# A new order for the last norms of a hybrid decoder block: sums inside the gates, a 1/rms buffer per tile, final norms on three engines

## The diff under test

VectorE's final norms move behind all adds, and only tile 3 and six chunks of tile 2 stay on VectorE. The others are done in two steps: GpSimd multiplies by 1/rms, ScalarE by the norm's weights. TensorE's sums of squares of tiles 0 and 1 move into the gate products of group 5, those of tile 2 into the last down product, those of tile 3 partly behind it; tile 3's sums get a bank of their own. Each tile has its own buffer for 1/rms. ScalarE takes three of tile 3's squares before 1/rms of tile 2. Tile 3 is stored chunk by chunk, and the order of the stores is new.

```diff
-    rst_before.update({("out", 0): ("ff", 2), ("out", 1): ("ff", 3), ("out", 2): ("out", 0), ("out", 3): ("out", 1)})
+    rst_before.update({("out", 0): ("ff", 2), ("out", 1): ("ff", 3), ("out", 2): ("xa", 3), ("out", 3): ("xa", 0)})
...
-        rst_of["out", m] = RX[:, m % 2, :]
+        rst_of["out", m] = (RX if m < 2 else RS)[:, m % 2, :]
...
-        return 6 if key[0] == "xa" else 0
+        return 6 if key[0] == "xa" else 1 if key == ("out", 3) else 0
+
+    def final_by_pool(m, c):
+
+        return m < 2 or (m == 2 and c >= 6)
... pe_ff, gate_up: between gate and up product of a column block
+                if gi == 5 and m >= 2 and ci == 1:
+                    for c in range(8):
+                        out_sum(m - 2, c)
... pe_ff, down
-                if gi == 5 and m == 3 and oc >= 2:
-                    out_sum(3, oc - 2)
+                if gi == 5 and m == 3:
+                    if oc == 3:
+                        for c in range(8):
+                            out_sum(2, c)
+                    if oc >= 4:
+                        out_sum(3, oc - 4)
... pe_ff
-                if gi == 5 and m >= 2:
-                    for c in range(8):
-                        out_sum(m - 2, c)
                 if before:
                     down(*before)
                 before = (gi, m)
-        for c in range(8):
-            out_sum(2, c)
         down(*before)
-        for c in (6, 7):
+        for c in range(4, 8):
             out_sum(3, c)
... act_ff
+        def gains(m, chunks):
+            for c in chunks:
+                act.wait_ge(*s_fin.at("rms", m, c))
+                act.activation(out=x_res[m][:, c, :], in_=x_res[m][:, c, :], func=AF.Copy, scale=gcol[:, 3, c:c + 1]).then_inc(*s_nrs.inc("gain", m, c))
+
         def silus(gi, m):
             for ci in range(groups[gi][1]):
+                if gi == 5 and m == 3:
+                    gains(0, ((0, 1), (2, 3, 4), (5, 6, 7))[ci])
+                if gi == 5 and m >= 2 and ci == 2:
+                    act_norm(act, ("out", m - 2), MT)
                 act.wait_ge(*s_gmm.at(gi, m, ci))
...
-                if gi == 5 and m >= 2:
-                    act_norm(act, ("out", m - 2), MT)
                 if gi == 5 and m:
                     squares(m - 1)
+        squares(3, range(3))
         act_norm(act, ("out", 2), MT)
-        squares(3)
+        squares(3, range(3, 8))
         act_norm(act, ("out", 3), MT)
+        gains(1, range(8))
+        gains(2, (6, 7))
... dve_ff
         def final(m):
             for c in range(8):
+                if final_by_pool(m, c):
+                    continue
...
-                if gi == 5 and m >= 2:
-                    final(m - 2)
                 if before:
                     adds(*before)
                 before = (gi, m)
+        adds(*before)
         final(2)
-        adds(*before)
         final(3)
... pool_ff
+        for m in range(4):
+            for c in range(8):
+                if final_by_pool(m, c):
+                    pool.wait_ge(*s_nrs.at("out", m))
+                    pool.wait_ge(*s_osq.at(m, c))
+                    pool.tensor_tensor(out=x_res[m][:, c, :], in0=x_res[m][:, c, :], in1=rst_of["out", m], op=ALU.mult).then_inc(*s_fin.inc("rms", m, c))
... sp_ff
-        for m in range(4):
-            for c in range(1, 8, 2):
+        def store(m, c):
+            if final_by_pool(m, c):
+                sp.wait_ge(*s_nrs.at("gain", m, c))
+            else:
                 sp.wait_ge(*s_mul.at("out", m, c))
-                sp.dma_start(out=outT_v[:, c - 1:c + 1, TILE[m] * MT:(TILE[m] + 1) * MT], in_=x_res[m][:, c - 1:c + 1, :]).then_inc(*t_out.dma(m, c))
+            lo = c if m == 3 else c - 1
+            sp.dma_start(out=outT_v[:, lo:c + 1, TILE[m] * MT:(TILE[m] + 1) * MT], in_=x_res[m][:, lo:c + 1, :]).then_inc(*t_out.dma(m, c))
+
+        for m, chunks in ((0, (1, 3, 5, 7)), (2, (1, 3, 5)), (1, (1, 3, 5, 7)), (2, (7,)), (3, range(8))):
+            for c in chunks:
+                store(m, c)
```

More of the change, by code:

```diff
@@ L474, in build @@
     t_out = sig("out_stored")
+    s_fin = s_xw
     banks = Banks()
@@ L1250, in silus, with squares @@
                 act.activation(out=sg[k % 2][:], in_=pb(1 + ci % 2), func=AF.Silu).then_inc(*s_sg.inc(gi, m, ci))
-        def squares(m):
+        def squares(m, chunks=range(8)):
             act.wait_ge(*s_umm.at(5, m, groups[5][1] - 1))
-            for oc in range(8):
+            for oc in chunks:
                 act.wait_ge(*s_xr3.at(5, m, oc))
```

## The computation

```python
def rmsnorm(x, g):
    xf = x.astype(jnp.float32)
    y = xf * lax.rsqrt(jnp.mean(xf * xf, axis=-1, keepdims=True) + EPS)
    return (y * g.astype(jnp.float32)).astype(x.dtype)
...
        hf = rmsnorm(x, norm_ffn_g[i])
        x = x + (jax.nn.silu(hf @ w_gate[i]) * (hf @ w_up[i])) @ w_down[i]
    return rmsnorm(x, norm_final_g)
```

## Baseline

| | |
|---|---|
| time, median of 3 runs | 1610.08 us (lowest 1608.88) |
| the profiled execution's own time | 1607.22 us |
| its span, slowest core (4) | 1605.7 us; all cores 1592.0 to 1605.7 |
| busy share of the span | TensorE 88%, VectorE 54%, ScalarE 37%, GpSimd 15% |
| mean granted clock of TensorE, core 4 | 0.957 |
| chain of waits, by engine | TensorE 62%, VectorE 13%, ScalarE 9%, issue 9%, DMA 5% |

### Its profile

The page is one execution under the profiler, slowest core; times in us unless marked ns, Lnnn a source line. Parts: engine busy times, 40 slices in busy tenths (PEclk is TensorE's granted clock), DMA queues, the critical chain, the costliest instruction groups (busy, mean ns, idle before and its releaser), DMA issues.

```text
span 1605.7 us, 23972 instructions; the slowest of 8 cores (1592.0 to 1605.7 us)
## 1 busy us (share of the span) xinstructions
PE 1409.0 (88%) x8390; PEld 660.7 (41%) x8390; DVE 865.2 (54%) x1216; ACT 596.7 (37%) x951; POOL 246.4 (15%) x170
## 2 busy tenths in 40 slices
PE   3898998989894779998977889989999999999974
PEld 1343444545453433343433334434444444444431
DVE  5155647888878726667572335544434434434445
ACT  2455555666764533232313344443111111111233
POOL 1343545353335110000000010000000000000000
PEclk8899999999997989999998999999999999999986
DMA  8811211110106968312195374005040312131013
GB/s 143 195 53 43 91 65 54 34 67 15 40 14 119 176 170 109 103 56 94 38 186 144 51 168 68 1 1 79 1 70 10 57 23 40 20 41 20 1 61 150
DMA packets 85684, 115.28 MB, mean 72 GB/s; under 512 B 8768, under 2 KB 55872, under 8 KB 83776
## 3 DMA queue, kind: packets, MB, share of 16 engines
q0 software_dynamic: 47856, 41.45, 18.7%
q1 hardware_dynamic: 36272, 71.37, 14.0%
q10 hardware_dynamic: 1440, 0.92, 0.2%
HBM read 129.49 MB, written 25.69 MB: 97 GB/s over the span
## 4 chain that ended last, share of the span: by engine, by line
PE 62%; DVE 13%; ACT 9%; issue 9%; DMA 5%; POOL 1%; DVEq 1%; ACTq 0%; SPq 0%; POOLq 0%
PE PS L71 62%; ACT L77 3%; DVE sb_RA L89 3%; DMA xr_s<-sb_xp 2%; DVE sb_R L86 2%; DVE sb_t L80 2%; DMA sb_RA<-xT_prev 2%; DVE sb_RX L80 2%; ACT sb_R L77 1%; DMA sb_R<-w_in 1%; DVE sb_RA L86 1%; ACT sb_RK L77 1%; DVE sb_Sst L80 1%; ACT sb_RB L77 1%; PE PS L74 1%
## 5 line engine op out<-in xcount | busy, mean ns | idle before, releaser
L71 PE MATMUL PS<-sb_R 128*128 128x512 bf16 (+2 forms) x2096 | 433.1, 357 | 28.5 <-DVE sb_R L86 9.4
L71 PEld LDWEIGHTS PS<-sb_R 128*128 128x128 bf16 x2096 | 184.1, 99 | 248.8 <-issue 60.1
L77 ACT ACTIVATE sb_sg<-PS 128x512 bf16<-128x512 f32 x88 | 52.5, 597 | 367.5 <-PE PS L71 364.4
L80 DVE TENSOR_TENSOR sb_aT<-PS,sb_sg 128x512 bf16<-128x512 f32 x88 | 60.8, 691 | 237.4 <-PE PS L71 231.2
L71 PE MATMUL PS<-sb_aT,sb_R 128*128 128x512 bf16 x704 | 165.1, 392 | 14.2 <-DVE sb_x_res L80 7.1
L71 PE MATMUL PS<-sb_RA 128*128 128x512 bf16 x592 | 146.6, 384 | 21.0 <-ACT sb_xbcT L77 7.8
L71 PE MATMUL PS<-sb_R,sb_Wob 128*128 128x512 bf16 x512 | 123.7, 396 | 13.3 <-ACT sb_R L77 12.1
L71 PEld LDWEIGHTS PS<-sb_aT,sb_R 128*128 128x128 bf16 x704 | 70.4, 100 | 103.6 <-issue 30.2
L71 PE MATMUL PS<-sb_R,sb_RA 128*128 128x512 bf16 x480 | 106.5, 379 | 1.0 <-DVE sb_R L86 0.9
L77 ACT ACT_TABLE_LOAD x69 | 88.5, 1283 | 27.6 <-PE PS L71 12.8
L80 DVE TENSOR_TENSOR sb_x_res<-sb_x_res,PS 128x512 f32<-128x512 f32 x112 | 75.8, 687 | 36.2 <-PE PS L71 36.0
(11 more groups left out here) (155 smaller groups left out, 1797.3 us busy)
## 6 DMA issues: line engine op xcount, KB each, us to landing
sb_RA<-xT_own SPq DMA_DIRECT2D x10, 1024.0 KB, 6.7
sb_RA<-xT_prev SPq DMA_DIRECT2D x8, 1024.0 KB, 8.9
sb_xp<-xT_own SPq DMA_DIRECT2D x24, 256.0 KB, 3.2
xr_s<-sb_xp SPq DMA_DIRECT2D x24, 256.0 KB, 3.2
hT_s<-sb_R SPq DMA_DIRECT2D x5, 1024.0 KB, 9.1
sb_R<-w_in POOLq DMA_DIRECT2D x9, 512.0 KB, 22.4
yT_s<-sb_ynT SPq DMA_DIRECT2D x16, 256.0 KB, 2.1
sb_R<-hT_s SPq DMA_DIRECT2D x4, 1024.0 KB, 9.3
```

The source lines that it names most:

```text
L71: return Quiet() if self.e is None else self.e.matmul(out=out, lhsT=lhsT, rhs=rhs, start=start, stop=stop)
L77: return Quiet() if self.e is None else self.e.activation(**kw)
L80: return Quiet() if self.e is None else self.e.tensor_tensor(**kw)
```

## Timing with the edit

Change in run time: -1.1%.

| | before | changed |
|---|---|---|
| ratio of the times, with 95% interval | 1 | 0.989 [0.9876, 0.9904] |
| in us, by that ratio of 1609.2 us | 1609.2 | 1591.5, so 17.7 us less (15.4 to 20.0) |
| profiled execution: time, span of its slowest core | 1607.22, 1605.7 (core 4) | 1590.35, 1588.8 (core 2) |
| busy share of the span, TensorE / VectorE / ScalarE / GpSimd | 88 / 54 / 37 / 15% | 88 / 54 / 38 / 17% |

The account below looks back on a forecast made before the run. The prediction took the last stage as bound by TensorE's order behind VectorE. From 1610 us it took 29.4 us of stops and slow products and added 6 us for a longer end: 1586 us, range 1580 to 1592.

Parts of the forecast that it names:

- What goes away up to the last down product: Last stage, TensorE behind VectorE's norms: 20.7 us of stops and 8.7 us of slow products removed, 29.4 us.
- The end gets longer: From the last down product to the span's end: about 13 us before, 19 us after, 6 more.
- That bytes hold the end: Behind ScalarE's last gain: 2.5 MB of stores at 378 GB/s at most, 6.6 us, and a good microsecond to land.
- SyncE's order keeps tile 3's stores back: At the end, SyncE's order keeps all of tile 3's stores behind ScalarE's ten gains, 6.4 us.
- GpSimd's products: Final norms on GpSimd: 1265 ns per product, tile 0's eight in 10 us, keeping ahead of ScalarE.
- The way to a slower kernel: GpSimd's float32 products take 5 us each, ScalarE waits in last gates and for tile 1: about 1625 us; over 2% slower 0.02.
- Silu late by half a microsecond: Last gates on ScalarE: added gains, norm and table loads delay silu about half a microsecond, hidden by the previous tile's down products.

## Afterwards

### Why the prediction was right in its mechanism and some microseconds too low

The main cause of the outcome: before, VectorE did the final norms of a tile ahead of the adds that free the PSUM banks of the next down products, so TensorE stood three times, for 7.08, 7.08 and 6.52 us (the third time for squares of tile 3, which need those adds too), and ran at 1.2 GHz for a while behind each stop. Moving the norms behind the adds takes that away. With only this move, and every norm still on VectorE, the kernel took 0.9904 [0.9863, 0.9944] of the time before; the whole change took 0.989 [0.9876, 0.9904]. In the last stage, measured on each core from the first add of tile 0 in the last group to the end, the move alone gains 16.6 us and the whole change 18.4 us.

The forecast of 1586 us, range 1580 to 1592, held by a narrow margin: measured were 1591.5 us (1589.2 to 1593.8), 17.7 us gained where 23.5 were forecast. One of its two large terms was right, the other too small by 4.5 us.

- **What goes away up to the last down product.** Forecast: 20.7 us of stops and 8.7 us of slow products, 29.4 us. Measured: 30.5 us on the slowest cores of the two profiles (77.0 against 46.5), 28.9 us in the mean of all cores (75.4 against 46.5). Right, and for the reason that it gave. The mean is lower because the slow products were read from the slowest core, where 15 of them took 6.2 us; on other cores they took as little as 4.75 us.
- **The end gets longer.** Forecast: from the last down product to the end 13 us before and 19 after, 6 more. Measured: 13.0 and 23.5 us, 10.5 more. This is the term that was mis-sized, and with it the time. The forecast let ScalarE's ten gains end, as they did (4.1 us for 1/rms of tile 3 behind the last product in place of 4.6, then 6.2 us of gains), and then had only 2.5 MB to store (ten chunks of 128x512 float32 are in fact 2.6 MB, 0.3 us more at its rate). It left out that the stores of tiles 1 and 2 had begun just 7 us earlier and were still queued: from the last gain to the end 13.2 us passed, where it had 6.6 and a good microsecond. Counted from the first of them it is 6.3 MB; the DMA engines were full from 1570 to 1586 us at 364 GB/s, against the 378 that the forecast took as a maximum. The Trainium skill, "DMA: Bandwidth & Descriptors", Specifications, gives an HBM limit of about 358 GB/s for each core; the windows here, 346 to 403 GB/s, lie around it.
- **That bytes hold the end.** Leaving out tile 1's 2.1 MB of stores, with every wait kept, shortened the end by 3.5 us, to 19.9 us, near the 19 that the forecast had. These bytes at 364 GB/s would be 5.8 us; the DMA engines then had gaps while ScalarE did its gains, so with that much less to store the gains hold the end again. With no gain on ScalarE at all and the same bytes the end stayed as it was (23.2 us). Sending tile 3's stores as soon as they are ready, rather than behind ScalarE's gains, gained nothing (0.9 us longer, which the scatter of the cores does not tell from no change). So the forecast's step that SyncE's order keeps tile 3's stores back was true as a fact of the program and worth nothing in time.
- **GpSimd's products.** Forecast at the 1265 ns of its squares, so that they keep ahead of ScalarE. Measured 1264 and 1273 ns, tile 0's eight in 9.9 us. The way to a slower kernel, products of 5 us, did not come.
- **Silu late by half a microsecond, hidden by down products.** TensorE had no wait there, as forecast.
- **The hand-over to GpSimd and ScalarE.** The forecast did not ask what it is worth by itself. It is worth nothing within about 1 us: with all norms back on VectorE in the new order the last stage took 69.8 us, against 69.9 us for the changed kernel on the same chip. VectorE then has 16 us of norms left, but that still feeds the stores as fast as the DMA engines take them.
- **The place of the sums.** Alone, in the old order, it gained 3.5 us of the last stage, and the kernel's time did not move measurably (0.9982 [0.9947, 1.0018]): a stop was cut from 7.08 to 5.19 us only, since TensorE also reached the same wait sooner. In the new order the rest of the change besides VectorE's move is worth 1.8 us (48.3 against 46.5 us up to the last down product). The hand-over has no part in it, since the kernel with all norms on VectorE also needed 46.5 us; which of the rest it is, the earlier sums, 1/rms and squares or the buffers and the bank, was not tried one by one.

About 29 us were won and about 10 given back, since all stores of three tiles now crowd behind the last product, where before the stores of tiles 0, 1 and 2 had gone out during and just behind TensorE's stops.

### What to carry to other kernels

Work that frees a buffer for the busiest engine goes ahead of work that only finishes output; look on the engine that does both for what stands between its last product and the add that the busiest engine waits for, before spreading the load over idle engines. Count such a stop with the slow products behind it. When the compute of an end is squeezed together, count its output bytes from the moment the first late store can go: 6.3 MB at some 360 GB/s are 17 us, and here neither another order of the issues nor handing the norms to more engines shortened them. What is left is to start the stores sooner; this was not tried, though the DMA engines were idle (share 0.01) for the 14 us ahead of them.

### What the runs showed of the hardware that was not expected

- GpSimd and VectorE hold each other up when both multiply tensors that lie in SBUF. Beside VectorE's adds, which have one input in PSUM, a GpSimd product of 128x512 float32 took 1273 ns and the add 686 ns, both as when alone. Behind the last add, two of GpSimd's products ran beside the first two of VectorE's 14 norms. Instructions of the changed kernel by tile: ns min/median/max, first and last start:

```profile
L80 POOL TENSOR_TENSOR sb_x_res<-sb_x_res,sb_RS x2: 1273/1496/1718, 1565.0 to 1566.2; 128x512 f32<-128x512 f32 x2
L86 DVE SCALAR_TENSOR_TENSOR sb_x_res<-sb_x_res,sb_gcol,sb_RS x14: 737/737/1749, 1566.0 to 1575.7; 128x512 f32<-128x512 f32 x14
```

  The second product, 1566.24 to 1567.96 us, took 1718 ns in place of 1273. The second norm, 1566.76 to 1568.51 us, took 1749 ns in place of 737 and ended 0.55 us behind that product; all norms behind it took 737 again. So the loss of about 1 us falls on one norm that waited for one product, on all eight cores alike (1749 to 1754 ns). The Trainium skill, "SBUF — State Buffer", section "SBUF: two separate sides", has VectorE and GpSimd share a port pair, as an exclusive lock, that VectorE needs when both of its inputs are tensors in SBUF; the trace agrees, for the norm waited the product out, and the adds with one input in PSUM lost nothing.
- With the 16 DMA engines full (share 1.03 to 1.10) the bytes per second still differed between windows of 4 us, from 286 to 403 GB/s, so a full share does not fix the rate.
